# The second quarter of x moves from ScalarE's DMA queue to SyncE's, behind the first piece of the weights

## The chip, the cores and the metric

The kernel runs on one core of one Trainium2 chip. The metric is the device time of one execution in microseconds (us). Times are the median of three runs of the same kernel. The profiled execution is a further one, with a record of every instruction and DMA.

## The reference

Two layers work on 256 tokens of 1024 features, all in fp32. Each layer is: a half-step SwiGLU feed-forward block (2816 hidden features), a mixing block with one input projection and three branches (retention, sliding-window attention with sinks, cross-attention into 256 memory tokens) whose gated sum goes through an output projection, and a second half-step feed-forward block. An RMSNorm stands ahead of each block and at the end.

```python
def rmsnorm(x, g):
    return x * lax.rsqrt(jnp.mean(x * x, axis=-1, keepdims=True) + EPS) * g

def swiglu(h, w1, w3, w2):
    return (jax.nn.silu(h @ w1) * (h @ w3)) @ w2

for l in range(DEPTH):                      # DEPTH = 2
    h = rmsnorm(x, norm_ffn1[l])
    x = x + 0.5 * swiglu(h, ffn1_w1[l], ffn1_w3[l], ffn1_w2[l])
    ...                                     # mixing block
    x = x + 0.5 * swiglu(rmsnorm(x, norm_ffn2[l]), ffn2_w1[l], ffn2_w3[l], ffn2_w2[l])
return rmsnorm(x, norm_final)
```

What matters here is the first block of the first layer: nothing can be multiplied before parts of x and of w1 and w3 are in the chip's memory.

## The kernel before

**Tiling.** Tokens lie in two tiles of 128 (TT = 2). All weights are laid out by the host as one stream of units of 128 x 2048 fp32, 1 MB each, in the order of use: 252 of them, 126 for each layer (NU). A unit holds four blocks of 128 x 512 columns. SyncE (SP) issues the stream, one DMA for each unit, into a ring of three buffers `raw` (RING = 3). Only the first two units (EARLY = 2) go out in four pieces of 128 x 512, 256 KB each (SUBS = 4), with a semaphore for each piece (`first_raw`).

**Precision.** TensorE multiplies in three passes to reach fp32: each weight unit is split into a high part `w_hi` (ScalarE, L784, or L789 for a piece) and the remainder `w_lo` (VectorE, L1054, or L1059 for a piece). `three_passes` (L442 to L444) multiplies low x by high w, high x by high w, and high x by low w. The transposed activations are kept in the same way, `hT_hi` (ScalarE, L800) and `hT_lo` (VectorE, L1071). The gain of the norm is a scale of that step; 1/rms is applied later, so TensorE need not wait for it.

**x.** The input x (256 x 1024, `x`) comes in three column parts, X_PARTS: columns 0 to 255, 256 to 511 (256 KB each, the two quarters) and 512 to 1023 (512 KB). Each has a semaphore x_loaded[n]. TensorE transposes x in blocks of 128 x 128 (L497): names x0_0 (first quarter), x0_1 (second quarter), and x1_0, x1_1 (third part).

**Order at the start.** Engines take their instructions in the order written, and wait on semaphores.

- SP: first quarter of x, four pieces of unit 0, third part of x, four pieces of unit 1, then unit 2 and on. Unit 3 waits until VectorE has split the four pieces of unit 0 (L355), unit 4 for those of unit 1, later ones for the split of the unit that had the buffer before.
- ScalarE (ACT): issues ident (the identity for transposes), gains and the second quarter of x; a wait for gains (L882); split of piece 0; high part of x0_0; split of piece 1; high part of x0_1; splits of pieces 2 and 3; high parts of x1_0 and x1_1; splits of unit 1's four pieces; split of unit 2; squares of x for the norm; split of unit 3. After the first Silu it issues the transfers of the memory tokens (2 x 1 MB).
- VectorE (DVE): the low parts, in the same order.
- TensorE (PE): eight matmuls on zeros (`warm`, L433); then what is below.

```python
pe.wait_ge(x_loaded[0], 16)
transpose_to(0, "x0_0", token_major(x), 0)
warm(3)
pe.wait_ge(x_loaded[1], 16)
transpose_to(0, "x0_1", token_major(x), 2)
warm(3)
first_unit()
```

`first_unit` takes the four pieces of unit 0 in turn. For a piece it waits for the split (`first_lo`), ahead of pieces 0 and 2 also for the halves of x0_0 and x0_1, and makes six matmuls (three for each token tile). After piece 1 it waits for x_loaded[2] and makes the eight transposes of x1. Then `project` runs unit 1, with a wait for each piece in its first tile. Each later unit is 24 such matmuls.

Of the kernel before, what the change touches and what calls it, by code (L numbers as in the profile page):

```python
# [30 lines left out]
P = 128  # L31
# [66 lines left out]
X_PARTS = [slice(0, BLK // 2), slice(BLK // 2, BLK), slice(BLK, D)]  # L98
# [68 lines left out]
def build(nc, x_in, mem_in, memt_in, stream, gains_in, gfin_in, rot_in, decay_in, mask_in, ident_in, out):  # L167
# [4 lines left out]
    with ctx:  # L172
# [10 lines left out]
        def new(name, shape, dt=F32, at=None):  # L183
            return place(name, shape, dt, at)[0]

        x = new("x", [P, TT, D])
# [68 lines left out]
        def sem(name):  # L255
            return ctx.enter_context(nc.semaphore(name))
# [6 lines left out]
        x_loaded = [sem(f"x_loaded{h}") for h in range(3)]  # L263
# [31 lines left out]
        def hi_out(l, name, c=0):  # L295

            b, _, j = where[name]
            return psum_hi[b], l * HIS[b] + c + (j + 1)
# [38 lines left out]
        @block.sync  # L337
        def _(sp):
            def x_part(n):
                cols = X_PARTS[n]  # L340
                sp.dma_start(x[:, :, cols], x_in[:, cols].rearrange("(t p) d -> p t d", p=P)).then_inc(x_loaded[n], 16)

            x_part(0)
            for u in range(EARLY):
                for j in range(SUBS):
                    cols = slice(j * BLK, (j + 1) * BLK)
                    sp.dma_start(raw[:, u, cols], stream[u, :, cols]).then_inc(first_raw[u * SUBS + j], 16)
                if u == 0:
                    x_part(2)
            for u in range(EARLY, DEPTH * NU):  # L350
                s = u % RING
                if u >= RING + EARLY:
                    sp.wait_ge(lo_split, u - RING - EARLY + 1)
                elif u >= RING:
                    sp.wait_ge(first_lo, (u - RING + 1) * SUBS)  # L355
                sp.dma_start(raw[:, s], stream[u]).then_inc(raw_loaded[s], 16)
            sp.wait_ge(final_ready, 1)
            sp.dma_start(out[0:P, BLK:D], stB[:, 0, BLK:D]).then_inc(out_stored[0], 16)
            sp.wait_ge(final_ready, 2)
            sp.dma_start(out[P:2 * P, 0:BLK], stB[:, 1, 0:BLK]).then_inc(out_stored[0], 16)  # L360
            sp.wait_ge(out_stored[0], TT * 16)
            sp.wait_ge(out_stored[1], TT * 16)
# [63 lines left out]
        def _(pe):  # L426
# [169 lines left out]
            for l in range(DEPTH):  # L596
# [142 lines left out]
                for s in STEPS:  # L739
                    if s[0] == "step":  # L740
                        step(s[1])
                        continue
                    _, i, chunk, half, _, inside = s
                    names = [f"{chunk}t{t}" for t in range(TT)]
                    if chunk == "skv":
                        project_kv(l, MIX_AT + i, names)
                        continue
                    hi, lo = (bT_hi, bT_lo) if chunk[0] == "u" or chunk[:2] in ("mk", "mv") else (hT_hi, hT_lo)
                    if i == 0:
                        continue  # L750

                    need = {("sq0", 0): ["xt0"], ("sq0", 1): ["xt1"], ("wo0", 0): ["mg0"], ("wo0", 1): ["mg1"]}
                    for name in need.get((chunk, half), []):
                        for j in range(2):
                            pe.wait_ge(*out_of(l, f"{name}_{j}"))
                    need = {"us0": "st", "ur0": "rt", "um0": "mpv"}
                    if chunk in need:
                        for j in range(2 * half, 2 * half + 2):
                            pe.wait_ge(*out_of(l, f"{need[chunk]}_{j}"))
                    project(l, MIX_AT + i, names, hi, lo, half, inside=(lambda: [step(n) for n in inside]) if inside else None)  # L760
# [4 lines left out]
        def _(act):  # L765
            act.dma_start(ident[:], ident_in).then_inc(ident_loaded, 16)
            act.dma_start(gains[:], gains_in).then_inc(gains_loaded, 16)
            act.dma_start(x[:, :, X_PARTS[1]], x_in[:, X_PARTS[1]].rearrange("(t p) d -> p t d", p=P)).then_inc(x_loaded[1], 16)

            act.wait_ge(still_ready, 1)  # L770
            nc.scalar.activation(junk[:, 0, 0:1], still[:, 0:1], ACT.Copy)
# [111 lines left out]
            for l in range(DEPTH):  # L883
# [110 lines left out]
                for s in STEPS:  # L994
                    if s[0] == "step":
                        step(s[1])
                        continue
                    _, i, chunk, _, last, inside = s
                    if i == 0:
                        continue  # L1000
                    for name in inside:
                        step(name)
                    if last:
                        evacuate(chunk)
                    split(l, MIX_AT + i + RING)
# [29 lines left out]
        def _(dve):  # L1035
# [113 lines left out]
            for l in range(DEPTH):  # L1149
# [127 lines left out]
                for s in STEPS:  # L1277
                    if s[0] == "step":
                        step(s[1])
                        continue  # L1280
                    _, i, chunk, _, last, inside = s
                    if i == 0:
                        continue
                    for name in inside:
                        step(name)
                    if last:
                        evacuate(chunk)
                    split(l, MIX_AT + i + RING)
# [102 lines left out]
```

## Time and profile before

| what | value |
|---|---|
| median of 3 runs | 1515.35 us |
| lowest and highest run | 1514.86 and 1515.44 us |
| the profiled execution's own time | 1514.35 us |
| its span, first to last instruction | 1512.4 us |
| mean granted clock of TensorE | 0.997 |
| DMA: moved, mean rate | 266.89 MB, 176 GB/s |
| instructions | 16913 |

All times of rows are us from the start of the span. A row of the timeline has the start of a group of like instructions, how long the group took, engine, line, operation, and what is written from what; in brackets stands how long the engine was idle before it and what ended that. PEld is the load of weights into TensorE, which overlaps PE. A DMA's time to landing counts from its issue to its semaphore. A granted clock of 1.00 is full speed.

### The profile page before, as it was taken

To read this page: it belongs to the slowest core of one execution; us is meant where nothing else is said; L and a number is where in the kernel's file an instruction comes from. 1 tells how busy PE (TensorE), PEld (TensorE's weight loads), DVE (VectorE), ACT (ScalarE), POOL (GpSimd) and SP (SyncE) were. 2 spreads that over 40 slices of the span, in tenths; PEclk is the share of its full clock that TensorE was granted. 3 is DMA by queue.
4 is the path that set the end of the run, shared out by engine and by line. 5 is a ranking of instruction groups with operands and counts; after the bars stand their busy time and mean duration, and the time that the engine had idled before them with its cause. 6 is when DMAs were issued, how large, how long until landed. Compare 5 with 4: busy or idle time off the path is not lost.

```text
span 1512.4 us, 16913 instructions
## 1 busy us (share of the span) xinstructions
PE 1499.4 (99%) x7126; PEld 1246.7 (82%) x7126; DVE 795.0 (53%) x728; ACT 739.3 (49%) x903; POOL 56.5 (4%) x64
## 2 busy tenths in 40 slices
PE   8999999999999999999999999999999999999998
PEld 6888888888888888888888888888888888888886
DVE  5554554564555465455465455546545464655544
ACT  5544454655445435444364444556644544454443
POOL 0000000220000000000000000004100000000000
PEclk9999999999999999999999999999999999999999
DMA  8655555433453445555465555543444534555551
GB/s 299 231 194 195 173 189 173 161 140 140 141 193 140 167 173 189 189 176 192 169 250 193 184 183 190 189 169 143 140 147 160 192 143 151 196 179 186 192 195 55
DMA packets 39290, 266.89 MB, mean 176 GB/s; under 512 B 4432, under 2 KB 5072, under 8 KB 7728
## 3 DMA queue, kind: packets, MB, share of 16 engines
q1 hardware_dynamic: 37120, 259.28, 48.5%
q10 hardware_dynamic: 1824, 5.63, 1.0%
q8 instruction: 56, 0.92, 0.2%
q0 software_dynamic: 272, 0.92, 0.2%
q14 instruction: 18, 0.15, 0.0%
HBM read 264.76 MB, written 1.05 MB: 176 GB/s over the span
## 4 chain that ended last, share of the span: by engine, by line
PE 97%; ACT 1%; DVE 1%; DMA 1%; issue 0%; ACTq 0%; POOLq 0%; POOL 0%; DVEq 0%
PE bank L442 29%; PE bank L444 29%; PE bank L443 29%; PE bank L497 4%; PE bank L636 1%; PE bank L729 1%; PE bank L712 1%; PE bank L622 1%; PE bank L610 1%; DMA x<-in_x 1%; ACT w_hi L784 0%; ACT prob L969 0%; PE bank L634 0%; DVE w_lo L1054 0%; PE bank L684 0%; PE bank L694 0%
## 5 line engine op out<-in xcount | busy, mean ns | idle before, releaser
L1054 DVE TENSOR_TENSOR w_lo<-raw,w_hi 128x2048 fp32r<-128x2048 f32 x244 | 561.7, 2302 | 555.5 <-ACT w_hi L784 554.9
L784 ACT ACTIVATE w_hi<-raw 128x2048 fp32r<-128x2048 f32 x244 | 466.7, 1913 | 351.9 <-PE bank L444 348.2
L442 PE MATMUL bank<-w_hi,hT_lo 128*128 128x512 f32 (+1 forms) x1312 | 517.0, 394 | 0.5 <-issue 0.2
L444 PE MATMUL bank<-w_lo,hT_hi 128*128 128x512 f32 (+1 forms) x1312 | 508.5, 388 | 0.0
L443 PE MATMUL bank<-w_hi,hT_hi 128*128 128x512 f32 (+1 forms) x1312 | 507.7, 387 | 0.0
L442 PEld LDWEIGHTS bank<-w_hi,hT_lo 128*128 128x128 f32 x1312 | 246.8, 188 | 51.7 <-issue 4.4
L444 PEld LDWEIGHTS bank<-w_lo,hT_hi 128*128 128x128 f32 x1312 | 246.5, 188 | 51.3
L443 PEld LDWEIGHTS bank<-w_hi,hT_hi 128*128 128x128 f32 x1312 | 247.0, 188 | 47.6
L442 PE MATMUL bank<-w_hi,gT_lo 128*128 128x512 f32 x352 | 137.4, 390 | 0.2
L444 PE MATMUL bank<-w_lo,gT_hi 128*128 128x512 f32 x352 | 137.0, 389 | 0.0
L443 PE MATMUL bank<-w_hi,gT_hi 128*128 128x512 f32 x352 | 137.0, 389 | 0.0
L442 PE MATMUL bank<-w_hi,bT_lo 128*128 128x512 f32 x320 | 126.4, 395 | 0.0
L444 PE MATMUL bank<-w_lo,bT_hi 128*128 128x512 f32 x320 | 124.7, 390 | 0.0
L443 PE MATMUL bank<-w_hi,bT_hi 128*128 128x512 f32 x320 | 124.6, 389 | 0.0
L795 ACT ACTIVATE gT_hi<-bank 128x512 fp32r<-128x512 f32 x44 | 26.3, 598 | 158.6 <-PE bank L497 158.6
L829 ACT ACTIVATE act_s<-bank,rstd 128x256 f32<-128x256 f32 x88 | 41.7, 475 | 104.3 <-PE bank L444 104.2
L1065 DVE TENSOR_TENSOR gT_lo<-bank,gT_hi 128x512 fp32r<-128x512 f32 x44 | 30.4, 692 | 92.9 <-ACT gT_hi L795 92.9
L442 PEld LDWEIGHTS bank<-w_hi,gT_lo 128*128 128x128 f32 x352 | 66.1, 188 | 14.6 <-issue 1.0
L444 PEld LDWEIGHTS bank<-w_lo,gT_hi 128*128 128x128 f32 x352 | 66.1, 188 | 13.8
L443 PEld LDWEIGHTS bank<-w_hi,gT_hi 128*128 128x128 f32 x352 | 66.1, 188 | 13.5
L444 PEld LDWEIGHTS bank<-w_lo,bT_hi 128*128 128x128 f32 x320 | 60.1, 188 | 12.6
L442 PEld LDWEIGHTS bank<-w_hi,bT_lo 128*128 128x128 f32 x320 | 60.1, 188 | 12.6 <-issue 0.7
(134 smaller groups left out, 916.9 us busy)
## 6 DMA issues: line engine op xcount, KB each, us to landing
raw<-in_stream SPq DMA_DIRECT2D x244, 1024.0 KB, 4.9
raw<-in_stream SPq DMA_DIRECT2D x8, 256.0 KB, 7.7
memT<-in_memt ACTq DMA_DIRECT2D x2, 1024.0 KB, 7.7
stB<-in_mem ACTq DMA_DIRECT2D x2, 1024.0 KB, 15.3
x<-in_x SPq DMA_DIRECT2D x1, 512.0 KB, 8.5
decay<-in_decay POOLq DMA_DIRECT2D x1, 512.0 KB, 10.3
gfin<-in_gfin ACTq DMA_DIRECT2D x1, 512.0 KB, 4.5
out<-stB ACTq DMA_DIRECT2D x2, 256.0 KB, 2.3
```

What stands on the lines that cost most here:

```text
L442: nc.tensor.matmul(dst, xl, w_hi[:, slot, a:b], start=first, stop=False)
L443: nc.tensor.matmul(dst, xh, w_hi[:, slot, a:b], start=False, stop=False)
L444: return nc.tensor.matmul(dst, xh, w_lo[:, slot, a:b], start=False, stop=last)
L497: last = nc.tensor.transpose(bank(name)[:, at:at + P], src(t, k0 + j), ident[:, :])
L610: last = nc.tensor.matmul(bank(name)[:, i * n:(i + 1) * n], sqT[rows, head // 2, tokens(b)], skT[rows, head // (SWA_H // SWA_KV), 0:n], st ...
L622: last = nc.tensor.transpose(bank(name)[:, i * P:(i + 1) * P], prob[:, g % 2, head, col:col + P], ident[:, :])
L636: last = nc.tensor.matmul(o[:, HD:2 * HD], pT[:, GRP + 2 * i + t, :], v[t], start=t == 0, stop=t == TT - 1)
L784: nc.scalar.activation(w_hi[:, s], raw[:, s], ACT.Copy).then_inc(hi_split, 1)
L795: nc.scalar.activation(dst[:, k0:k0 + 2, :].rearrange("p k t -> p (k t)"), bank(name)[:, :], ACT.Copy).then_inc(hisem(name), 1)
L829: nc.scalar.activation(act_s[:, t, :], bank(up)[:, 0:FC], ACT.Silu, scale=rstd[:, t:t + 1]).then_inc(silu_ready[t], 1)
L1054: nc.vector.tensor_tensor(w_lo[:, s], raw[:, s], w_hi[:, s].bitcast(F32), ALU.subtract).then_inc(lo_split, 1)
L1065: nc.vector.tensor_tensor(lo[:, k0:k0 + 2, :].rearrange("p k t -> p (k t)"), bank(name)[:, :], hi[:, k0:k0 + 2, :].bitcast(F32).rearrange( ...
```

## The change

The DMA of x's second quarter is no longer issued by ScalarE, as its third, but by SyncE, between pieces 0 and 1 of unit 0. Destination, source, size and semaphore stay, and so do all waits.

```diff
--- before.py
+++ after.py
@@ -345,6 +345,8 @@
                 for j in range(SUBS):
                     cols = slice(j * BLK, (j + 1) * BLK)
                     sp.dma_start(raw[:, u, cols], stream[u, :, cols]).then_inc(first_raw[u * SUBS + j], 16)
+                    if (u, j) == (0, 0):
+                        x_part(1)
                 if u == 0:
                     x_part(2)
             for u in range(EARLY, DEPTH * NU):
@@ -765,7 +767,6 @@
         def _(act):
             act.dma_start(ident[:], ident_in).then_inc(ident_loaded, 16)
             act.dma_start(gains[:], gains_in).then_inc(gains_loaded, 16)
-            act.dma_start(x[:, :, X_PARTS[1]], x_in[:, X_PARTS[1]].rearrange("(t p) d -> p t d", p=P)).then_inc(x_loaded[1], 16)
 
             act.wait_ge(still_ready, 1)
             nc.scalar.activation(junk[:, 0, 0:1], still[:, 0:1], ACT.Copy)
```

## Rows read from the trace of the kernel before

**Rows 1.** The page: busy time of PE, share of the span, instructions.
```profile
PE 1499.4 (99%) x7126; PEld 1246.7 (82%) x7126; DVE 795.0 (53%) x728; ACT 739.3 (49%) x903; POOL 56.5 (4%) x64
```

**Rows 2.** Waits of PE over the whole span: us in total, times, longest.
```profile
PE bank L497 <- DMA x<-in_x: 2.8, 1, 2.8
...
PE bank L622 <- DVE prob L1212: 0.4, 2, 0.2
```

**Rows 3.** The chain that ended last, from 0 us: start us, us, what.
```profile
1.74 8.07 DMA x<-in_x
```

**Rows 4.** SP's queue, 0 to 60 us: start us, us, what it issues.
```profile
1.24 1.87 SPq L347 DMA_DIRECT2D raw<-in_stream  x4
3.15 0.52 SPq L341 DMA_DIRECT2D x<-in_x  x1
...
6.49 0.71 SPq L347 DMA_DIRECT2D raw<-in_stream  x1
...
7.24 50.88 SPq L356 DMA_DIRECT2D raw<-in_stream  x11
```

**Rows 5.** DMA issues, one at a time, 1 to 7.3 us; last: to landing.
```profile
raw<-in_stream SPq DMA_DIRECT2D x1, 256.0 KB, 4.5
...
raw<-in_stream SPq DMA_DIRECT2D x1, 256.0 KB, 6.9
...
x<-in_x ACTq DMA_DIRECT2D x1, 256.0 KB, 8.1
...
x<-in_x SPq DMA_DIRECT2D x1, 512.0 KB, 8.5
...
raw<-in_stream SPq DMA_DIRECT2D x1, 256.0 KB, 7.9
...
raw<-in_stream SPq DMA_DIRECT2D x1, 1024.0 KB, 9.6
```

**Rows 6.** Timeline of all engines, 5 to 10 us: start us, us, what.
```profile
5.40 1.02 PE L497 MATMUL bank<-ident,x 128*128 128x128 f32 x4
...
6.25 0.81 PE L433 MATMUL bank<-still 128*128 128x512 bf16 x3
...
7.37 0.88 DVE L1071 SCALAR_TENSOR_TENSOR hT_lo<-bank,gains,hT_hi 128x256 fp32r<-128x256 f32 x2
8.63 0.63 ACT L789 ACTIVATE w_hi<-raw 128x512 fp32r<-128x512 f32 x1 [1.29 <-DMA raw<-in_stream]
9.29 0.69 DVE L1059 TENSOR_TENSOR w_lo<-raw,w_hi 128x512 fp32r<-128x512 f32 x1 [1.04 <-ACT w_hi L789]
```

**Rows 7.** Stretches of 2 to 14 us: busy by engine, clock, DMA, GB/s.
```profile
2.00:7.00 5.00, 4.97 (x15) 2.26 (x15) 0.28 (x1) 2.51 (x5) 0.00 (x0) 1.00 0.90 245
7.00:14.00 7.00, 4.20 (x15) 3.08 (x15) 4.02 (x8) 2.85 (x6) 0.00 (x0) 0.76 1.05 405
...
9.86:13.00 3.14, 3.14 (x10) 2.26 (x11) 1.24 (x4) 1.88 (x4) 0.00 (x0) 0.50 1.08 423
```

**Rows 8.** Timeline of all engines, 15 to 25 us: start us, us, what.
```profile
15.30 1.04 PE L497 MATMUL bank<-ident,x 128*128 128x128 f32 x8
...
17.38 2.21 ACT L789 ACTIVATE w_hi<-raw 128x512 fp32r<-128x512 f32 x4
...
18.39 2.48 DVE L1059 TENSOR_TENSOR w_lo<-raw,w_hi 128x512 fp32r<-128x512 f32 x4
...
19.21 0.47 PE L442 MATMUL bank<-w_hi,hT_lo 128*128 128x512 f32 x1
...
19.46 1.93 ACT L784 ACTIVATE w_hi<-raw 128x2048 fp32r<-128x2048 f32 x1
...
21.43 2.29 DVE L1054 TENSOR_TENSOR w_lo<-raw,w_hi 128x2048 fp32r<-128x2048 f32 x1 [0.56 <-ACT w_hi L784]
...
24.78 0.39 PE L442 MATMUL bank<-w_hi,hT_lo 128*128 128x512 f32 x1
```

**Rows 9.** Timeline of ACT, 24 to 75 us: start us, us, what.
```profile
42.38 1.92 ACT L784 ACTIVATE w_hi<-raw 128x2048 fp32r<-128x2048 f32 x1 [2.73 <-DMA raw<-in_stream]
```

## The prediction

> **What bounds the kernel now.** I read the page first, then the waits of PE, then the chain and the timeline of the first 25 us, and last the DMA issues one by one. The page says that PE is busy for 1499.4 of 1512.4 us [rows 1]. The waits of PE say where the rest is: 2.8 us until the second quarter of x has landed, and nothing else in the body that comes to more than 0.4 us [rows 2]. From 19.2 us on PE hardly waits, so time that the start gives back is kept to the end as long as the weights are ready when PE asks for them; and no more can be won than the start holds.
>
> The chain begins with that transfer: ACT issues it at 1.74, 8.07 us later it lands at 9.81 [rows 3]. PE had done the transposes of the first quarter and its three warm matmuls by 7.06 [rows 6], and PE takes its work in order, so the first unit's first piece, split long before, also waits behind the second quarter. The wait has a second price: between 9.86 and 13.00 PE runs at a granted clock of 0.50, which is the 1.2 GHz level, after it was at 1.00 (2.4 GHz) up to 7 us and then idle for 2.8 us [rows 7].
>
> **What the change does to the queues.** The transfer leaves ACT's queue, where it stood behind ident and gains, and stands third in SP's: x's first quarter, piece 0 of unit 0, x's second quarter, piece 1, and so on. Bytes and packets are the same. SP's four first issues take 1.87 us, 0.47 each [rows 4], so each later issue moves by up to 0.47 us; they wait in the queue for some 7 us anyway [rows 5], which hides this unless the queue counts from the issue. ACT has one issue less to make, which is worth nothing: the code has it wait for gains before its first split (L882), and then for piece 0.
>
> **Where the quarter lands.** Piece 0 is issued at 1.24 and lands after 4.5 us, at 5.74; piece 1 is issued one issue of 0.47 later, at about 1.7, and lands after 6.9, at 8.6 [rows 4, 5]. In the new order the quarter lies between them, so these two are its bounds in a queue that is served in order; I take the middle, 7.2. Piece 1 is now behind 256 KB more of its own queue, but of these bytes the most had been moved beside it before 8.6 anyway, from ACT's queue on the same engines. I therefore leave piece 1 at 8.6 and all that follows where it was: the third part of x at 3.15 + 8.5 = 11.65, the last piece of unit 1 at 6.49 + 7.9 = 14.39, unit 2 at 7.24 + 9.6 = 16.84 [rows 4, 5]. Bounds for this: 0.47 later by the issue; 0.5 earlier, if the slow stretch of 2 to 7 us, 245 GB/s with both queues at work beside 405 afterwards, gets part of the later rate (the quarter's 0.26 MB takes 1.07 us at the one and 0.65 at the other, and piece 1 stands behind some of it too) [rows 7].
>
> **PE's new start.** From 7.25: four transposes, 0.5 us at full clock (the eight of 15.30 took 1.04; the four of 5.40 took 1.02, which is the other bound), three warm matmuls at 0.8 [rows 6, 8], so 8.6. The first quarter's halves are ready at 7.37 + 0.88 = 8.25. Six matmuls of piece 0, at 0.23 us each (the 24 from 19.21 to 24.78 give 5.57 / 24) are 1.4, to 10.0. Piece 1 was landed when ACT took it at 8.63, and its low half was ready at 9.29 + 0.69 = 9.98 [rows 6]; six matmuls more end at 11.4. Then PE wants the third part of x, which lands at 11.65. So its eight transposes begin at about 11.7 instead of 15.30 [rows 8]: 3.6 us earlier. The quarter may land as late as 7.4 without changing this; every us after that costs one.
>
> **What follows it.** The order behind those transposes is the same as before: ACT makes the high halves, DVE the low ones, then the split of unit 1's piece 0 (DVE at 18.39), and PE starts unit 1 at 19.21 [rows 8]. All of it moves by 3.6: DVE's splits begin at 14.8, PE starts unit 1 at 15.6 and ends it at 21.2 instead of 24.78. ACT's four splits begin at 13.8 and the last at 15.4, a us after that piece has landed. The next bound is unit 2. Before, ACT was busy until 19.46 when it took it; now it is free at 13.8 + 2.21 = 16.0 and waits for the landing at 16.84. 16.9 + 1.93 for the high half, + 2.29 for the low one, and 0.1 to PE is 21.2 to 21.3, when PE is just done with unit 1 [rows 8]. So this path gives 24.78 − 21.25 = 3.5 us. What is late next would be unit 2: each us by which it lands later costs one.
>
> Behind that there is cover. ACT and DVE move by 2.5 us, PE by 3.5, so the splits lose 1.0 of their lead. The tightest stretch is the one in which tables and memory inputs share the DMA engines: unit 7 lands only at 42.38, where ACT has waited 2.73 us for it [rows 9]. But its turn on PE comes five units after unit 2, at 24.78 + 5 x 5.57 = 52.6, and its split, 1.9 + 2.3, ends near 47, so some 6 us of lead become 5. These loads are issued behind ACT's and POOL's work and move with it. Unit 3, whose issue waits for the split of piece 3, goes out earlier as well.
>
> **The sum.** Twelve matmuls, transposes and warm matmuls stay; what goes is 2.8 us of wait, and 3.14 us at half clock that come to about 1.5 [rows 7]; the new waits (0.2 to 0.3 for the third part of x, a tenth or two for unit 2, some tenths for piece 1) give back about 0.8. The two paths give 3.6 and 3.5; I take 3.5. The profiled execution took 1514.35 us, 1.95 beside its span of 1512.4; less 3.5 it is 1510.85. The median of the runs is 1515.35, 1.0 above it, so I forecast 1511.8. 0.2% is 3.0 us, about what a measurement of this kernel can tell from no change, so the forecast is only just on the far side of it.
>
> **The rivals.**
> - *It lands late, or the clock falls all the same.* If the quarter lands with piece 1, at 8.6, the transposes of the third part start at 8.65 + 0.5 + 0.8 + 2.8 = 12.75: 2.5 us, 1512.8. If PE's pause of 1.5 us then also costs the clock, the old stretch holds, 15.30 − 9.81 = 5.5 us from landing to those transposes, and they start at 14.1: 1.2 us, 1514.1. With the clock low and the quarter at 7.2 it is 12.7 and 2.6 us. For it: PE has been busy only since 2 us, and 512-column warm matmuls are what it had for most of it. Against: the clock was still 1.00 from 2 to 7 us and fell only behind the long wait [rows 7]. 0.22.
> - *The queue doesn't matter.* All transfers run on the same engines, which are 0.90 busy from 2 to 7 us [rows 7]. If the landing is set by the bytes in flight whatever queue they are in, the quarter lands near 9.8 again, and the time stays 1515.3. Against: piece 0, issued half a us before it, landed 4 us before it [rows 3 to 5]. 0.07. The Trainium skill, "DMA: Bandwidth & Descriptors", section "Issuing engines are not separate DMA queues", says that DMAs of all issuing engines interleave on the same engines, so that another issuer saves sequencer time only; by it alone the move wins nothing and costs SP one issue, 0 to 0.5 us lost. The same page, "Queues, rings and completion order", has each engine take turns between the queues that have work for it and go through one queue in ring order; by that the third place in SP's queue is worth the 3.5 us that I forecast. The landings at 5.74 and 9.81 in this trace agree better with the second.
> - *SP's queue becomes the bound, and it is slower.* The quarter stands ahead of pieces 1 to 7, x's third part and unit 2. Suppose its passage there costs them all the 4.07 us from piece 0's landing (5.74) to its own old one (9.81), and nothing comes back from ACT's queue. Then the third part lands at 15.7 instead of by 15.30, and unit 2 at 20.9; 4.35 us of splits later, with the tenth to PE, it is 25.35, against 24.78: 0.6 slower, 1515.9. It decides from 3.6 us of delay on, and would need 6.6 for a loss of 0.2%. Against: 256 KB pass in 0.65 to 1.07 us at the rates seen. 0.05, of which 0.02 is over 0.2%.
>
> **How the numbers follow.** The forecast has the remaining 0.66. Its own range: 0.47 later (3.0 us, 1512.3) to 0.5 earlier, with the spread between runs, 1511.1. Late landing reaches from 1512.8 to 1514.1. To leave out no more than 2 in 10 the range goes from 1510.9 to 1514.2, without the no-change and the slower case (0.12) and with a few in a hundred below. Faster by over 0.2% takes a gain of 3.0: most of the forecast's 0.66, 0.57. The rest of it, the late landing and no change are within 0.2%: 0.41. Slower by over 0.2%: 0.02.
>
> **What would show it.** In the profile after: the DMA issue of x on SP at about 1.7, landing at 7.2 (5.74 to 8.6); PE's L497 transposes of it at 7.3 with no wait of PE of over 1 us after 7 us; a granted clock of 1.00 from 7 to 13 us; the x8 transposes at 11.7, waiting for x; unit 1 at 15.6; ACT waiting for a landing ahead of its first 128x2048 split at 16.9; PE at 21.2 with unit 2; and from there on the profile of before. It is wrong if piece 1 or x's third part land a us or more later than before, if the clock is 0.50 anywhere from 7 to 13 us, or if a wait of PE for a split appears between 25 and 60 us.

## The result and the profile after

The changed kernel takes 1510.68 us (median of 12 runs, 1510.22 to 1511.33), the kernel before 1514.53 (12 runs, 1512.56 to 1515.51). The ratio is 0.9975, with a 95% interval of 0.9966 to 0.9984: faster by 3.85 us, or 0.25%. The profiled execution took 1510.64 us, against 1514.35 before. The forecast was 1511.8 in a range of 1510.9 to 1514.2, so the measured time lies 0.2 us below the range. The direction, the mechanism and most of the steps came out as forecast; the absolute time did not. Two further executions of the kernel before, of 1884 and 3140 us, are left out of every number here.

First the page (span; busy time of the engines) and the waits of PE, which answer to [rows 1, 2].

```profile
span 1508.8 us, 16913 instructions
...
PE 1498.0 (99%) x7126; PEld 1245.2 (83%) x7126; DVE 794.6 (53%) x728; ACT 739.9 (49%) x903; POOL 56.4 (4%) x64
```

```profile
PE bank L435 <- POOL still L369: 2.0, 1, 2.0
PE bank L499 <- DMA x<-in_x: 0.6, 1, 0.6
PE bank L624 <- DVE prob L1213: 0.4, 2, 0.2
```

The span is 3.6 us shorter. The wait for the second quarter has shrunk from 2.8 to 0.6 us; the 0.4 us of the softmax step (`prob`) and the 2.0 us at the start are what they were. The chain and SP's queue answer to [rows 3, 4].

```profile
1.74 5.61 DMA x<-in_x
```

```profile
1.24 0.45 SPq L347 DMA_DIRECT2D raw<-in_stream  x1
1.74 0.43 SPq L341 DMA_DIRECT2D x<-in_x  x1
2.21 1.42 SPq L347 DMA_DIRECT2D raw<-in_stream  x3
3.66 0.43 SPq L341 DMA_DIRECT2D x<-in_x  x1
...
7.35 52.19 SPq L358 DMA_DIRECT2D raw<-in_stream  x12
```

The quarter is issued at 1.74 as before, now by SP, and lands 5.61 us later, at 7.35 instead of 9.81. The third part of x is issued half a us later than before (3.66 instead of 3.15). The DMA issues one at a time (last column: us from issue to landing), in order of issue: piece 0, the quarter, piece 1, third part, unit 2. They answer to [rows 5].

```profile
raw<-in_stream SPq DMA_DIRECT2D x1, 256.0 KB, 4.8
...
x<-in_x SPq DMA_DIRECT2D x1, 256.0 KB, 5.6
...
raw<-in_stream SPq DMA_DIRECT2D x1, 256.0 KB, 6.4
...
x<-in_x SPq DMA_DIRECT2D x1, 512.0 KB, 7.6
...
raw<-in_stream SPq DMA_DIRECT2D x1, 1024.0 KB, 9.1
```

Piece 0 lands at 6.04, the quarter at 7.35, piece 1 at 8.6, the third part at 11.26 and unit 2 at 16.45. The later issues cost nothing: piece 1 lands where it did, and the third part and unit 2 land 0.4 us earlier. The timeline of all engines answers to [rows 6, 8].

```profile
5.97 0.81 PE L435 MATMUL bank<-still 128*128 128x512 bf16 x3
...
7.39 0.66 PE L499 MATMUL bank<-ident,x 128*128 128x128 f32 x4 [0.61 <-DMA x<-in_x]
...
8.52 0.50 PE L444 MATMUL bank<-w_hi,hT_lo 128*128 128x512 f32 x1
...
9.30 0.69 DVE L1060 TENSOR_TENSOR w_lo<-raw,w_hi 128x512 fp32r<-128x512 f32 x1 [0.83 <-ACT w_hi L790]
...
11.57 1.03 PE L499 MATMUL bank<-ident,x 128*128 128x128 f32 x8
...
13.65 2.21 ACT L790 ACTIVATE w_hi<-raw 128x512 fp32r<-128x512 f32 x4
...
14.65 2.49 DVE L1060 TENSOR_TENSOR w_lo<-raw,w_hi 128x512 fp32r<-128x512 f32 x4
...
15.48 0.47 PE L444 MATMUL bank<-w_hi,hT_lo 128*128 128x512 f32 x1
...
16.52 1.92 ACT L785 ACTIVATE w_hi<-raw 128x2048 fp32r<-128x2048 f32 x1 [0.67 <-DMA raw<-in_stream]
...
18.47 2.29 DVE L1055 TENSOR_TENSOR w_lo<-raw,w_hi 128x2048 fp32r<-128x2048 f32 x1 [1.33 <-ACT w_hi L785]
...
21.03 0.40 PE L444 MATMUL bank<-w_hi,hT_lo 128*128 128x512 f32 x1
```

PE takes the transposes at 7.39, piece 0 at 8.52, the third part's transposes at 11.57 instead of 15.30, unit 1 at 15.48 instead of 19.21 and unit 2 at 21.03 instead of 24.78. The third part had landed 0.3 us before its transposes began, so PE didn't wait for it. ACT now waits 0.67 us for unit 2's landing ahead of its split, which before it took late. The last view is busy time by stretch (engines, then granted clock, DMA share, GB/s), which answers to [rows 7].

```profile
2.00:7.00 5.00, 4.76 (x15) 2.00 (x15) 0.07 (x1) 2.04 (x4) 0.00 (x0) 1.00 0.87 236
7.00:14.00 7.00, 6.61 (x34) 5.10 (x35) 5.16 (x11) 4.76 (x12) 0.00 (x0) 1.00 1.05 405
...
9.86:13.00 3.14, 3.14 (x19) 2.54 (x18) 2.21 (x5) 1.98 (x6) 0.00 (x0) 1.00 1.07 419
```

The clock stays at 1.00 where it was 0.50, and the DMA rates are the same in both stretches (236 beside 245, 405 beside 405). No bytes move faster; they only come in another order.

### The profile page after: what moved, and what is told of

The parts are those of the page before. It is cut to its first block, busy times and chain, and to the rows that moved or that the text cites. A ratio compares the mean times of both kernels' runs of the same rounds, so it can differ in the third digit from the quotient of the medians.

```text
span 1508.8 us, 16913 instructions
## 1 busy us (share of the span) xinstructions
PE 1498.0 (99%) x7126; PEld 1245.2 (83%) x7126; DVE 794.6 (53%) x728; ACT 739.9 (49%) x903; POOL 56.4 (4%) x64
## 4 chain that ended last, share of the span: by engine, by line
PE 97%; ACT 1%; DVE 1%; DMA 0%; issue 0%; SPq 0%; POOLq 0%; POOL 0%; ACTq 0%; DVEq 0%
PE bank L444 29%; PE bank L446 29%; PE bank L445 29%; PE bank L499 4%; PE bank L638 1%; PE bank L731 1%; PE bank L714 1%; PE bank L624 1%; PE bank L612 1%; ACT w_hi L785 0%; ACT prob L970 0%; PE bank L636 0%; DMA x<-in_x 0%; DVE w_lo L1055 0%; PE bank L686 0%; PE bank L695 0%
```

## The experiments

Each batch ran on one chip beside further runs of the kernel before; the medians of before were 1514.46, 1514.03 and 1514.24 in the three batches. All ratios are to those, with 95% intervals. In all there are 117 runs of before.

**Before and after once more.** No edit.

> The kernel before, once more. The forecast added 1.0 us to the profiled execution's 1514.35 because three runs had a median of 1515.35. Theory (offset): 1515.35 was a high draw of a spread of some 3 us and this kernel's median comes out near 1514.5, so that the sum 1510.85 needed no offset. Rival (gain): the median is 1515.3 again, and the change is worth over 4 us, more than the start shows. In the profile either way: x's second quarter lands at 9.8 and the clock is 0.50 for some 3 us after; if the fall of the clock differs from execution to execution, this profile shows it at another time or not at all, with a span up to 1.5 us shorter.

> The changed kernel once more, on the same chip as the others. Both theories: span 1508.8 within 0.3, clock 1.00 throughout the start, quarter lands near 7.4, unit 2 starts near 21.0. Theory (offset): 3.6 to 3.8 us under the kernel before in the median. Rival (gain): over 4 us.

Before: 1514.68 (ratio 1.0, 0.999 to 1.0009). After: 1510.76 (0.9974, 0.9964 to 0.9984); in the third batch again 1510.66 (0.9979, 0.997 to 0.9988).

> The changed kernel, beside the next one on the same chip. 1510.7, runs within 1.1 us of each other.

The two repeats of the changed kernel were profiled too. The quarter lands at 7.9 (1.72 + 6.2) in one and at 6.3 (1.72 + 4.6) in the other, the third part's transposes begin at 11.89 and 11.20, the clock reads 1.00 throughout, and the spans are 1508.9 and 1509.0. So a landing from the same place differs by 1.6 us between executions, and inside these bounds the end hardly moves.

The three runs with the median of 1515.35, on which the forecast of the absolute time was built, were a high draw; the gain over the fuller medians is 3.6 to 3.8 us. The profile of before, stretches as above, shows where its spread may come from:

```profile
9.86:13.00 3.14, 2.81 (x11) 2.16 (x12) 1.67 (x4) 1.88 (x4) 0.00 (x0) 0.70 1.07 418
13.00:15.30 2.30, 2.30 (x9) 1.79 (x8) 0.84 (x2) 0.00 (x0) 0.00 (x0) 0.67 0.87 298
```

Here the low clock began later than in [rows 7] and reached past 13 us: the means of 0.70 and 0.67 are 1.9 and 1.5 us of half clock in these two stretches. The landing of the quarter (1.74 + 8.4 = 10.1), the wait of PE (2.5 us) and the span (1512.7) are close to those of the first profile. The 117 runs of before fall in a group of 25 from 1512.0 to 1513.0, a gap of 0.6 us, and 92 from 1513.6 to 1516.2. The mean granted clock is on record for 105 of them: it is 0.999 in 21 of the 24 short ones among these and 0.998 in three, and 0.998 or 0.997 in all 81 longer ones. Half clock for 3.1 us of 1512 lowers that mean by 0.001. But a low clock at the very end, where PE has little left to do, moves it by as much: from 1500 to 1508 us it is 0.76 in the changed kernel's profile and 0.95 in that of the filled kernel below. So these means support the reading that the short runs had no low clock at the start, and don't prove it. The 31 runs of the changed kernel lie within 1510.2 to 1511.4.

**The wait filled, the landing left.** PE gets twelve more warm matmuls while it waits in the kernel before.

```diff
                     transpose_to(0, "x0_0", token_major(x), 0)
-                    warm(3)
+                    warm(15)
                     pe.wait_ge(x_loaded[1], 16)
```

> The kernel before, with 15 warm matmuls instead of 3 ahead of the wait for the second quarter, so that PE is busy until the quarter lands at 9.8. Output unchanged. Theory (two prices: 2.2 us of wait and 1.5 us of low clock): the quarter still lands at 9.8, the clock stays at 1.00, the third part's transposes start near 14.0 instead of 15.3, and the time is 1.3 to 1.5 us under before. Rival (the clock costs nothing, since pieces and x's third part bind anyway): within 0.3 us of before. Rival (the clock falls whatever PE does at that time): 0.50 is seen again after 9.8.

1512.78, runs from 1512.49 to 1513.24 (0.9989, 0.998 to 0.9998). Timeline of PE and the stretches:

```profile
5.79 3.40 PE L433 MATMUL bank<-still 128*128 128x512 bf16 x15
...
9.85 0.66 PE L497 MATMUL bank<-ident,x 128*128 128x128 f32 x4 [0.66 <-DMA x<-in_x]
...
13.73 1.03 PE L497 MATMUL bank<-ident,x 128*128 128x128 f32 x8
```

```profile
9.86:13.00 3.14, 3.14 (x16) 2.54 (x17) 1.70 (x5) 1.88 (x4) 0.00 (x0) 1.00 1.06 418
13.00:15.30 2.30, 2.30 (x15) 1.97 (x15) 0.56 (x2) 0.93 (x3) 0.00 (x0) 1.00 0.96 337
```

The quarter lands at 9.8 as ever, the clock stays at 1.00, and the third part's transposes begin at 13.73. So 1.7 us of the 3.7 are the clock's, and the time is that of the lowest group of before. The other 2.0 us, from 1512.78 to the changed kernel's 1510.76, come with the earlier landing. The rivals that the clock costs nothing, or falls whatever PE does, are out.

**First on ACT's queue.** The quarter stays with ACT, ahead of ident and gains.

```diff
+            act.dma_start(x[:, :, X_PARTS[1]], ...).then_inc(x_loaded[1], 16)
             act.dma_start(ident[:], ident_in).then_inc(ident_loaded, 16)
             act.dma_start(gains[:], gains_in).then_inc(gains_loaded, 16)
-            act.dma_start(x[:, :, X_PARTS[1]], ...).then_inc(x_loaded[1], 16)
```

> The quarter stays on ACT's queue, but is issued first there, at 0.75, ahead of ident and gains. Theory (its place in a queue sets when it lands, and two queues share the engines by turns): it lands by about 5, beside x's first quarter; but ident now lands behind it, near 6 to 7 instead of 3.7, and PE's first transposes wait for ident, gains land near 8, and ACT's first split waits for them: PE starts piece 0 near 10, a gain of 1 to 2.5 us. Rival (ACT's queue itself is slow for it): it still takes 8 us to land and the time is that of before or worse.

1512.25 (0.9986, 0.9977 to 0.9995), 2.2 us under before. The quarter lands at 0.75 + 4.0 = 4.8, so ACT's queue isn't slow for what stands first in it. What stands third lands late here too: gains, 56 KB, at 1.79 + 6.7 = 8.5. PE now waits, in place of it, for ident and above all for the halves that ACT and DVE make only when gains are there:

```profile
PE bank L442 <- DVE hT_lo L1071: 2.7, 1, 2.7
...
PE bank L497 <- DMA ident<-in_ident: 0.3, 1, 0.3
```

In the profiled execution (1514.37) the low clock came again behind that new wait of 2.7 us; the other ten runs lie within 1511.64 to 1513.12. Its stretches:

```profile
9.86:13.00 3.14, 2.16 (x7) 1.76 (x8) 3.14 (x8) 2.31 (x6) 0.00 (x0) 0.81 1.07 421
13.00:15.30 2.30, 2.30 (x7) 1.63 (x7) 0.37 (x1) 0.00 (x0) 0.00 (x0) 0.51 0.89 301
```

**The place on SP's queue.** The changed kernel with x_part(1) before piece 0, behind piece 1, and behind piece 3:

```diff
-                    if (u, j) == (0, 0):      # changed kernel
+                    if (u, j) == (0, 1):      # or (0, 3); or x_part(1) right behind x_part(0)
                         x_part(1)
```

> The changed kernel with the quarter one place further ahead on SP's queue, before piece 0. Theory (landing goes by place, and once the quarter is there by 7.4 piece 1 and x's third part bind): it lands near 5.7 and piece 0 near 7.3; piece 1 and the third part stay at 8.6 and 11.3; PE starts piece 0 near 9.4 (piece 0's split and the first halves are later), so the time is that of the changed kernel to 0.5 us above it. Rival (every us by which the quarter is earlier is a us won): 1.5 us under the changed kernel.

> The quarter on SP's queue one place further back, behind piece 1. Theory: it lands near 8.6, piece 1 near 7.3, PE waits some 1.5 to 2 us and the third part's transposes begin near 12.8 at full clock: 1.0 to 1.3 us above the changed kernel, 2.5 under before; if the clock falls in some executions, those are up to 1.5 us longer and the runs spread over more than 1 us. Rival (the place on SP's queue doesn't matter, only that it isn't ACT's): the time of the changed kernel.

> The quarter on SP's queue behind piece 3, just ahead of x's third part. Theory: it lands near 10.2, some 0.4 later than on ACT's queue before; the wait of PE is 3 us, the clock falls, and the time is that of before to 0.5 us above it. Rival (only that it isn't ACT's queue matters): the time of the changed kernel.

Landing is issue time plus the last column of these rows, in the order before piece 0, behind piece 1, behind piece 3 (issued at 1.2, 2.2 and 3.15):

```profile
x<-in_x SPq DMA_DIRECT2D x1, 256.0 KB, 3.8
```

```profile
x<-in_x SPq DMA_DIRECT2D x1, 256.0 KB, 6.1
```

```profile
x<-in_x SPq DMA_DIRECT2D x1, 256.0 KB, 6.5
```

| place of the quarter | lands at | median us | ratio to before, 95% interval |
|---|---|---|---|
| SP, before piece 0 | 5.0 | 1511.17 | 0.9984, 0.9975 to 0.9993 |
| SP, behind piece 0 (the change) | 7.35 | 1510.66 to 1510.76 | 0.9974 to 0.9979 |
| SP, behind piece 1 | 8.3 | 1511.34 | 0.9986, 0.9977 to 0.9995 |
| SP, behind piece 3 | 9.65 | 1514.03 | 1.0002, 0.9993 to 1.0011 |
| ACT, third (before) | 9.8 | 1514.0 to 1514.5 | |

On SP's queue the landing follows the place. Each landing is that of one execution; in the six profiles with the quarter at the changed kernel's place it is 6.3 to 7.9, a wider spread than the steps of 1 to 1.4 us between the later rows. The last row but one is the plainest: on SP's queue too, the quarter is worth nothing if it stands where it lands as late as before (9.65, where I had expected 10.2). Further ahead isn't better either, as expected: piece 0 lands later, and PE waits 1.75 us for DVE's halves. The half us by which the first and the third row lie above the changed kernel is small: their intervals overlap with its own, and it did not run in that batch. Behind piece 1 the third part's transposes begin at 12.27, 0.7 behind the changed kernel, where I had expected over a us:

```profile
12.27 1.03 PE L499 MATMUL bank<-ident,x 128*128 128x128 f32 x8
```

All but one of its 11 runs lie within 1511.03 to 1511.54, the other at 1513.72. So with a pause of PE of 1.3 us, as in the profile, at most one run of 11 paid for the clock. Behind piece 3 the pause is 3.2 us, and the clock fell; the stretches, of an execution of 1515.06 us:

```profile
7.00:9.30 2.30, 0.00 (x0) 0.00 (x0) 2.11 (x4) 1.33 (x4) 0.00 (x0) 0.82 1.04 383
9.86:13.00 3.14, 3.14 (x10) 2.24 (x10) 1.32 (x3) 1.88 (x4) 0.00 (x0) 0.50 1.08 414
13.00:15.30 2.30, 2.30 (x7) 1.72 (x7) 0.76 (x2) 0.00 (x0) 0.00 (x0) 0.50 1.02 358
```

The clock is low from before 9.3 to 15.3, about twice as long as in [rows 7], and the third part's transposes begin at 16.2. Its runs spread from 1512.08 to 1515.41, as those of before do.

**The same place, the wait filled.** Behind piece 3, with warm(17) instead of warm(3).

> The quarter behind piece 3 on SP's queue, with 17 warm matmuls instead of 3 ahead of PE's wait for it. Theory (the spread and the late group of runs come from the clock that falls in the wait, the rest from the landing): runs within 1.1 us of each other, near 1512.6, which is the lowest group of the kernel with the long wait. Rival (the spread comes from the DMAs' landing): spread of 3 us as without the filling, median near 1513 to 1514.

1512.93, from 1512.47 to 1513.61 (0.9994, 0.9985 to 1.0003); span 1511.0 in the profile, clock 1.00 throughout. The spread and the upper runs are gone. Together with the filled kernel of the first batch this says that most of the spread of before is the clock's.

**No warm matmuls behind the quarter.** The second warm(3) of the changed kernel is taken out.

> The changed kernel without the three warm matmuls behind the quarter's transposes, 0.65 us of PE ahead of piece 0. Output unchanged. Theory (piece 1's split at 10.0, the third part's landing at 11.3 and unit 2's at 16.4 are next in line): 0.0 to 0.3 us under the changed kernel. Rival (PE's own work behind the quarter's landing sets the end): 0.65 us under it. Rival (the short pause costs the clock): over it, and a wider spread.

> The changed kernel without the three warm matmuls behind the quarter's transposes, this time beside the changed kernel. Theory (unit 2's landing and split are next in line): 0.2 to 0.4 us under it. Rival (the 0.2 us seen were the chip's or the day's): within 0.1.

The second batch gave 1510.51 (0.9979, 0.997 to 0.9988), the third 1510.80 (0.998, 0.9971 to 0.9989) beside 1510.66 of the changed kernel. So the 0.2 us of the second batch were the batch's, and my estimate of 0.2 to 0.4 missed. The profile from the third says why there was little to win:

```profile
11.62 1.04 PE L499 MATMUL bank<-ident,x 128*128 128x128 f32 x8
...
16.59 1.92 ACT L784 ACTIVATE w_hi<-raw 128x2048 fp32r<-128x2048 f32 x1 [0.70 <-DMA raw<-in_stream]
```

The third part's transposes (11.62) and the split of unit 2 (16.59, waiting for the landing) are where they are in the changed kernel. So the 0.65 us of PE's own work ahead of piece 0 aren't on the path here; the landings are. No version tried is measurably faster than the changed kernel.

**No warm matmuls at the start.** The changed kernel without warm(8).

> The changed kernel without the eight warm matmuls at PE's start. Theory (the clock has a price of its own, whatever PE waits for): PE starts at its low rate at 3.8 us; the transposes, the three warm matmuls and, for some 3 to 4 us from there, the first pieces' matmuls take twice as long, so 0.5 to 1.5 us above the changed kernel. Rival (PE's rate in the first 8 us doesn't matter, since transfers bind): the time of the changed kernel.

1512.52, in two groups: five runs from 1510.85 to 1511.21 and six from 1512.52 to 1513.87 (0.999, 0.9981 to 0.9999). Timeline of PE and a stretch of an execution of 1513.87 us:

```profile
7.79 1.12 PE L498 MATMUL bank<-ident,x 128*128 128x128 f32 x4 [1.10 <-DMA x<-in_x]
8.70 1.49 PE L435 MATMUL bank<-still 128*128 128x512 bf16 x3
...
14.56 1.04 PE L498 MATMUL bank<-ident,x 128*128 128x128 f32 x8
```

```profile
7.00:9.30 2.30, 1.51 (x6) 1.16 (x7) 1.53 (x3) 1.16 (x3) 0.00 (x0) 1.00 1.02 388
```

The order of transfers is that of the changed kernel, and the quarter lands at 7.7. But from its transposes to those of the third part PE takes 6.8 us (7.79 to 14.56) where it took 4.2, with no wait in between: 2.6 us more by PE's rate. Three warm matmuls take 1.49 us where they took 0.81. The granted clock reads 1.00 all the same. I had expected 0.5 to 1.5 us above the changed kernel; the groups lie 0.2 to 0.6 and 1.9 to 3.2 us above its 1510.66. What parts the two groups was not seen, as no run of the shorter one was profiled.

## Why the prediction was right or wrong

**The queue and the landings: right.** The quarter was to land at 7.2 between 5.74 and 8.6, and landed at 7.35; piece 1 stayed at 8.6. I left the third part at 11.65 and unit 2 at 16.84, with 0.5 earlier as a bound; they came 0.4 earlier, at 11.26 and 16.45. The 0.47 us by which SP issues later did nothing. That the quarter came within 0.2 us of the forecast is in part luck: 7.2 was the middle between two bounds, and the repeats had 6.3 and 7.9.

**PE's new start: right, but for the waits.** The third part's transposes were forecast at 11.7 and came at 11.57, unit 1 at 15.6 and came at 15.48, unit 2 at 21.25 and came at 21.03. The clock stayed up. Behind that no new wait of PE appeared, so nearly all of the start's gain reached the end: 3.75 us at unit 2, 3.6 in the span. But the third part's transposes were to wait for x, and x was there 0.3 us earlier. In the sum the wait for the quarter was to go whole, and 0.8 us of new waits to come back; what is left is 0.6 us for the quarter itself. The 3.5 rests on the two paths and not on that split.

**The size of the gain: 0.2 to 0.4 us small.** I took 3.5; the profiled executions differ by 3.71 and the medians by 3.85. My split, 2.8 of wait and 1.5 of clock less 0.8, has in its place 2.0 by the landing and 1.7 by the clock, as the filled kernel parts them.

**The step that failed is the conversion to the median.** "The median of the runs is 1515.35, 1.0 above it, so I forecast 1511.8." I took the 1.0 us between the profiled execution and three runs for a constant beside the span, and carried it over to the changed kernel. Most of it was a high draw: the median of 12 runs is 1514.53, 0.2 above the profiled execution. And the spread from which it was drawn is what the change removes. What lies beside the span remained: 1.95 us in the profile of before, 1.98 in its second one (1512.7 and 1514.68), 1.84 in that of after (1508.8 and 1510.64). The rest is that before spreads over 4 us by what the clock does in and after PE's long pause: with the pause filled, the spread is under 1.2 us, at either place of the quarter. Three runs had met its upper part. The sum for the profiled execution, 1510.85, was 0.2 from what it measured, and without the 1.0 the measured 1510.68 would have been close to the forecast; the range, built around 1511.8 and down to 1510.9, ended 0.2 above it. The clock's part also had a wider price than the one profile showed, as the group of 25 runs without it and the execution with twice as long a stretch at the low level make likely. None of those 25 was profiled; that they had no low clock rests on their mean granted clock and on the time of the filled kernel.

**The rivals.** The late landing and the fallen clock did not come: not one of 31 runs of the changed kernel is above 1511.4. But the argument against the fallen clock, that it was still 1.00 from 2 to 7 us, was misread from that column: the warm matmuls of that stretch ran at the low rate, eight in 3.57 us where 15 took 3.40 in the filled kernel.

```profile
2.03 3.57 PE L433 MATMUL bank<-still 128*128 128x512 bf16 x8 [2.03 <-POOL still L367]
```

"The queue doesn't matter" is out in its strict form, since the quarter did not land near 9.8 again. The Trainium skill's rule of ring order within one queue ("DMA: Bandwidth & Descriptors", "Queues, rings and completion order") agrees with the four landings of the table on SP's queue. The turns between queues, the other half of that rule, don't by themselves explain the landing before. The quarter had 120 KB ahead of it on ACT's queue (ident and gains), and still landed as late as behind 1280 KB on SP's. Packets, MB and share of the engines for SP's queue (q1) and ACT's (q10), in the kernel before, from 7 to 8 us and, for ACT's alone, from 9 to 10:

```profile
q1 hardware_dynamic: 189, 0.35, 94.8%
q10 hardware_dynamic: 28, 0.02, 6.9%
...
q10 hardware_dynamic: 9, 0.01, 2.1%
```

By 7 us ACT's queue had moved 0.34 of its 0.39 MB. The rest trickled until 9.8 beside SP's. Why that tail is so slow stays open, and with it why the third place on ACT's queue is a late one. The Trainium skill's rule that another issuer saves only sequencer time (same page, "Issuing engines are not separate DMA queues") agrees with the rates of both stretches, which are unchanged. What would follow from it alone by the prediction, that the move wins nothing, did not come: what the change won is order, not rate. The slower case, SP's queue as the bound, needed 3.6 us of delay; there was none.

## What to carry to other kernels

When many transfers start at once, ask which one the first engine waits for, and give it the place in the queue that lands it just before it is needed: here one place further ahead or back costs about half a us in the medians, and three places back cost all of the gain. A pause of TensorE near the start has two prices, the wait and the clock, and the second is drawn anew in each execution; so forecast against the profiled execution's own time, and don't carry its distance to a median of a few runs over to a kernel without the pause. Filling the pause with idle matmuls is a cheap test of how much is the clock's.

## What the runs showed that was not expected

- The same kernel before meets the low clock differently: from 9.86 to 13.00 in one execution, partly between 9.86 and 15.30 in the other, at nearly the same span (1512.4 and 1512.7). With a pause of 3.2 us one execution had it from before 9.3 to 15.3. With pauses of up to 1.3 us, as the profiles show them, it came in one run of 42 at most (31 runs of the changed kernel, 11 of the quarter behind piece 1), to go by the times.
- The granted clock reads 1.00 from the start of the record in every profile, also where PE's rate is the low one: without the eight warm matmuls, three take 1.49 us at a reading of 1.00. With them three took 0.81 in the first profile of before and 1.48 in the second, again at 1.00. Ahead of the first fall the matmuls' own durations tell the clock, not that column.
